# Attention on VectorE: row maxima of the next block ahead of the combination of this block's two maps

**Profiler page.** The page is one execution under the profiler, slowest core; times in us unless marked ns, Lnnn a source line. Parts: engine busy times, 40 slices in busy tenths (PEclk is TensorE's granted clock), DMA queues, the critical chain, the costliest instruction groups (busy, mean ns, idle before and its releaser), DMA issues. The chain is left out here.

```text
span 2752.3 us, 30645 instructions
## 1 busy us (share of the span) xinstructions
PE 2610.0 (95%) x12450; PEld 2111.7 (77%) x12450; DVE 1157.2 (42%) x1847; ACT 832.0 (30%) x1471; POOL 139.9 (5%) x165
## 2 busy tenths in 40 slices
PE   8699989889999999999999998998999999999997
PEld 7588867667888888878777886766878888887875
DVE  0457356656333311145662455655521111114554
ACT  0522244435111111134553124444421111113443
POOL 0001000002000000001010010000200000000000
PEclk9999989999999999999999999998999999999998
DMA  5262110012444411135451112001211111114544
GB/s 203 60 216 94 32 47 24 24 54 97 153 134 148 142 47 46 54 138 170 137 178 54 46 32 47 24 31 54 100 62 46 47 54 46 46 54 139 182 138 145
DMA packets 209080, 243.61 MB, mean 89 GB/s; under 512 B 9531, under 2 KB 170156, under 8 KB 207916
## 3 DMA queue, kind: packets, MB, share of 16 engines
q1 hardware_dynamic: 197644, 200.74, 23.2%
q0 software_dynamic: 11296, 40.92, 4.3%
HBM read 224.05 MB, written 17.58 MB: 88 GB/s over the span
## 5 line engine op out<-in xcount | busy, mean ns | idle before, releaser
L1736 PE MATMUL ps<-hT,wsp 128*128 128x512 f32 (+1 forms) x2080 | 829.6, 399 | 15.9 <-DVE hT L1558 6.6
L1738 PE MATMUL ps<-hT,wsp 128*128 128x512 f32 (+1 forms) x2080 | 815.3, 392 | 0.0
L1737 PE MATMUL ps<-hT,wsp 128*128 128x512 f32 (+1 forms) x2080 | 814.5, 392 | 0.0
L1103 DVE TENSOR_TENSOR wsp<-raw,wsp 128x1024 fp32r<-128x1024 f32 (+2 forms) x140 | 168.1, 1200 | 843.5 <-ACT wsp L670 698.5
L1736 PEld LDWEIGHTS ps<-hT,wsp 128*128 128x128 f32 (+1 forms) x2080 | 390.2, 188 | 105.7 <-issue 15.2
L1738 PEld LDWEIGHTS ps<-hT,wsp 128*128 128x128 f32 (+1 forms) x2080 | 389.5, 187 | 88.2 <-issue 2.1
L1737 PEld LDWEIGHTS ps<-hT,wsp 128*128 128x128 f32 (+1 forms) x2080 | 390.3, 188 | 81.2 <-issue 2.0
L670 ACT ACTIVATE wsp<-raw 128x1024 fp32r<-128x1024 f32 x84 | 89.1, 1061 | 778.5 <-PE ps L1738 611.0
L2034 PE MATMUL ps<-hT,asp 128*128 128x512 f32 x1032 | 248.8, 398 | 11.9 <-DVE asp L1634 11.7
L2034 PE MATMUL ps<-wsp,asp 128*128 128x512 f32 x1080 | 254.2, 392 | 3.3 <-DVE asp L1634 3.1
L2034 PEld LDWEIGHTS ps<-hT,asp 128*128 128x128 f32 x1032 | 196.5, 191 | 58.4 <-DVE hT L1627 8.5
(11 more groups left out here) (193 smaller groups left out, 2483.4 us busy)
## 6 DMA issues: line engine op xcount, KB each, us to landing
raw<-in_w_down SPq DMA_DIRECT2D x104, 512.0 KB, 3.5
raw<-in_w_gate_up SPq DMA_DIRECT2D x88, 512.0 KB, 3.8
F<-in_w_mod SPq DMA_DIRECT2D x80, 512.0 KB, 5.1
raw<-in_w_in SPq DMA_DIRECT2D x48, 512.0 KB, 3.8
out_x<-W POOLq DMA_DIRECT2D x32, 512.0 KB, 3.4
F<-in_w_down SPq DMA_DIRECT2D x28, 512.0 KB, 4.2
W<-out_x POOLq DMA_DIRECT2D x24, 512.0 KB, 6.0
raw<-in_w_out SPq DMA_DIRECT2D x16, 512.0 KB, 3.5
```

Of the source, the lines that this page charges most:

```text
L1103: v.tensor_tensor(wsp[0:np_, r, 1, 0:w], raw[0:np_, r, 0:w], wsp[0:np_, r, 0, 0:w].bitcast(F32), ALU.subtract).then_inc(s_lo, 1)
L1736: mm(o, a(0), b(0), start=start, stop=False)
L1737: mm(o, a(0), b(1), start=False, stop=False)
L1738: return mm(o, a(1), b(0), start=False, stop=stop)
```

**Timings so far.**

| quantity | value |
|---|---|
| time, median of 3 runs | 2753.14 us (2749.99 to 2757.75) |
| profiled execution: time / span | 2754.09 us / 2752.3 us |
| TensorE matmul busy | 2610.0 us (95%) |
| VectorE busy | 1157.2 us (42%) |
| ScalarE busy | 832.0 us (30%) |
| mean granted TensorE clock | 0.976 of full speed |

**Computes.**

```python
for i in range(S // Q_BLOCK):                      # 8 blocks of 128 queries
    s = einsum('bqhmd,bkhmd->bhmqk', q[:, q0:end], k[:, :end]) * scale   # m: two maps
    s = where(rel >= 0, s + bias, -inf)
    p = softmax(s, axis=-1)
    a = p[:, :, 0] - lam * p[:, :, 1]
    outs.append(einsum('bhqk,bkhv->bqhv', a, v[:, :end]))
```

**Patch.** In VectorE's program of a head, the two `maxes` calls of the next block are issued ahead of `combine` of this block. `combine` (and for one block `gated(2)`) follows them. No instruction is added or removed, and the programs of the other engines stay as they were.

```diff
                     for b in range(NT):
-                        combine(h, b)
-                        if h == 0 and b == 7:
-                            gated(2)
                         for m in range(2):
                             if b < NT - 1:
                                 maxes(h, b + 1, m)
                             elif h < HEADS - 1:
                                 maxes(h + 1, 0, m)
+                        combine(h, b)
+                        if h == 0 and b == 7:
+                            gated(2)
                         if b == 0 and h:
                             values_out(h, 0)
```

**Predicted.** TensorE was taken to bound the kernel in attention. Heads 0 to 2 cost 22 us a layer, head 3 about nothing; two layers give 44 us, less a few of existing turn waits: 2793 us, between 2772 and 2812.

**Effect.** Change in run time: +1.7%.

The changed kernel took 2800.10 us (median of 4 runs, 2798.93 to 2803.93) against 2754.89 us for the kernel before (median of 4 runs): the ratio is 1.017, with a 95% interval of 1.0155 to 1.0184. That is 45 us slower.

A forecast was written before the change was run, and what follows sets the result against it.

The forecast's parts named there:

- one term: Heads 0 to 2, both layers: later combinations make TensorE wait some 7.5 us a head, 22 us in a layer.
- another, put at nothing: Head 3, without filling matmuls: the earlier exponentials give back about what the later turn takes.
- The main cause: Attention: the combination, moved behind two maxima, ends after the turn's old start; new TensorE wait, about 1.0 us in most blocks.
- The maxima gain little in front: VectorE's queue in attention: standing first gains the maxima little, since they wait for the scores anyway.
- The sizes block by block: Heads 0 to 2: first block nothing, five blocks 1.0 us each, one 2.2 us, the last about 0.5 us.

**Why the prediction was right, and where its sum was off.**

The forecast was 2793 us, between 2772 and 2812, and slower. The kernel took 2800.10 us against 2754.89 us before. It was right in its direction and its cause. That the sum came so near is in part luck: one term was too large and another, put at nothing, was not.

- **The main cause, as forecast: TensorE stands at the turn (its transposes of the combined map) until the combination has come.** VectorE took its work in program order. Put behind the next block's maxima, the combination waits for scores that it does not need, and its result reaches TensorE too late. TensorE's wait at the turn rose from 6.8 to 39.8 us in the first layer. When two filling steps (matmuls of a projection that do not depend on the block) were moved from behind the turn to ahead of it, so that TensorE came later, the changed order cost 11.8 us (2773.58 against 2761.76 us) instead of 45.2 us.
- **The maxima gain little in front.** That held in heads 0 to 2, where they wait for scores: only 2.8 us of TensorE's waits for exponentials went there, in the first layer. In head 1, block 3, VectorE idled 3.99 us ahead of them with the combination's input ready.
- **The sizes block by block.** A wait of 1.0 us was forecast for head 1, block 3, and 0.82 us was measured; 2.2 us for head 0, block 6, and 2.02 us. For heads 0 to 2 together 22 us in a layer were forecast; they grew by 18.4 us in layer 1 (166.49 to 184.86 us) and by 20.7 us in layer 2, from 4.6 to 8.2 us a head where 7.5 were forecast. The turn waits of layer 1 there came to 22.2 us in 21 places, about 1 us each as forecast, against 1.8 us before. About 5 us of other waits, for exponentials and copies, went away, and 2.7 us of busy time was added.
- **Head 3: this term was wrong.** The prediction held that, in this head without filling matmuls, the earlier exponentials give back about what the later turn takes, and put it at nothing. Head 3 grew from 49.69 to 54.29 us in layer 1, and by as much in layer 2; with the changed order there alone it grew to 53.12 us in each layer, and that kernel took 2758.42 us, a ratio of 1.0026. As a balance of waits the term was nearly right: 8.2 us of waits for exponentials went, and the turn's waits rose by 9.8 us, from 3.4 to 13.2 us. What it left out is TensorE's own work. In the late blocks of this head TensorE runs an output-projection tile behind the turn. Before, that tile was hidden under the exponentials; now it stands between the late turn and the next scores, and the matmuls on this path ran slowly, as the rows below show.
- **The two misses partly cancel.** In layer 1 the forecast had 3.6 us too much for heads 0 to 2 and 4.6 us too little for head 3, in layer 2 1.3 us too much and 4.6 us too little. The forecast of 2793 us lay 7 us under the measured median.

The late part of head 3, layer 1, on TensorE before (timeline; scores L1980, turn L1999, output tile L2034):

```profile
555.78 1.77 PE L1980 MATMUL ps<-F 64*128 64x512 f32 x8 [1.81 <-ACT F L886]
...
560.07 0.88 PE L1999 MATMUL ps<-cst,F 128*128 128x128 f32 x6 [1.21 <-DVE F L1412]
...
560.71 1.63 PE L2034 MATMUL ps<-wo_a,hT 128*128 128x512 f32 x6
...
564.20 1.99 PE L1980 MATMUL ps<-F 64*128 64x512 f32 x8 [1.86 <-ACT F L886]
```

and after:

```profile
573.41 1.33 PE L1999 MATMUL ps<-cst,F 128*128 128x128 f32 x5 [3.14 <-DVE F L1412]
574.67 3.36 PE L1980 MATMUL ps<-F 64*128 64x512 f32 x8
...
582.58 1.54 PE L1999 MATMUL ps<-cst,F 128*128 128x128 f32 x6 [2.72 <-DVE F L1412]
583.77 2.60 PE L2034 MATMUL ps<-wo_a,hT 128*128 128x512 f32 x6
586.30 1.99 PE L1980 MATMUL ps<-F 64*128 64x512 f32 x8
```

Before, from scores to scores took 8.42 us: TensorE waited 1.21 us at the turn, the output tile ended at 562.34 us, and TensorE then waited 1.86 us for the exponentials. After, the same round, from 574.67 to 586.30 us, took 11.63 us. That is 3.2 us more, of the 4.6 us by which the head grew. The waits inside it were not longer (2.72 us against 3.07 us; the 3.14 us belong to the round ahead). But scores, turn and tile took 3.36, 1.54 and 2.60 us, 7.50 us in sum, instead of 1.77, 0.88 and 1.63, which is 4.28: 3.2 us more, and no wait for exponentials was left to hide it.

**What to carry to other kernels.**

On an engine that takes its work in order, an instruction whose input comes late holds everything behind it, so ask of each exchange which of the two has its input first and whose result is needed first. Here the combination had both, and it filled idle time while the scores were on their way. Compare the end of the moved work with the time at which its consumer arrives, block by block; slack of that kind can be bought back by giving the consumer other work first, as the two filling steps showed, but not for nothing (8 us here). A balance of waits is not enough: a wait that goes away can uncover work that it had hidden, as the output tile here.

**What the runs showed of the hardware.**

TensorE's granted clock fell in parts of head 3 with either order. In the kernel before, layer 1, it was 0.50, the 1.2 GHz level, from 543 to 553 us (windows view, the third column from the end), after waits of 2.23 and 2.02 us:

```profile
537.90 0.55 PE L1999 MATMUL ps<-cst,F 128*128 128x128 f32 x3 [2.23 <-DVE F L1412]
...
540.90 2.50 PE L1980 MATMUL ps<-F 64*128 64x512 f32 x8 [2.02 <-ACT F L886]
```

```profile
543.00:553.00 10.00, 7.80 (x32) 5.50 (x31) 8.68 (x18) 3.74 (x9) 0.00 (x0) 0.50 0.00 0
```

With the changed order the clock was also low later. In the late part of head 3 the clock was, before and after:

```profile
555.78:560.10 4.32, 3.11 (x19) 1.90 (x19) 2.71 (x6) 2.08 (x6) 0.00 (x0) 1.00 0.02 4
```

```profile
574.67:582.60 7.93, 5.21 (x20) 2.92 (x19) 5.58 (x9) 4.12 (x10) 0.00 (x0) 0.72 0.01 2
```

1.00 is the 2.4 GHz level; 0.72 is a mean over a stretch that was partly at 1.2 GHz. Before that stretch TensorE had waited 4.63, 2.72 and 3.14 us at three turns, which began at 557.50, 565.44 and 573.41 us. The same eight score matmuls took 3.36 us after and 1.77 us before, a factor of 1.9. The Trainium skill, page "TensorE: Matmul & The Clock Gate", section "What's actually happening", gives the idle array half the clock of the busy one; the factor of 1.9 agrees.

With the old order a slow clock in head 3 cost no time that shows. These are the stretches of head 3, from its first scores to its last, first in both layers of the kernel before, then in layer 1 of the kernel with the old order and two filling steps moved ahead of the turn:

```profile
514.51:564.20 49.69, 37.79 (x192) 27.17 (x192) 30.09 (x65) 23.09 (x66) 1.64 (x1) 0.86 0.07 22
1832.13:1881.82 49.69, 39.36 (x192) 28.31 (x192) 30.10 (x65) 23.09 (x66) 1.64 (x1) 0.83 0.07 22
```

```profile
516.58:566.26 49.68, 36.25 (x191) 25.40 (x192) 30.10 (x65) 23.17 (x66) 1.64 (x1) 0.93 0.07 22
```

The mean clock went from 0.83 to 0.93 and the busy time of TensorE from 39.36 to 36.25 us, and the head took the same time: TensorE's waits took up the difference. With the changed order its scores no longer wait for exponentials, and in the late round above the slower matmuls made the head longer. How much of the 4.6 us the clock accounts for in the whole head is not shown. In layer 1 the busy time of TensorE rose by 3.1 us and its idle time by 1.5 us, in layer 2 by 1.8 and 2.8 us, and the head grew by 4.6 us both times.
